# The last and first product blocks around each norm done by half of the tokens, with the first two in turns at every tile

## The chip, the cores and the metric

One core of one Trainium2 chip runs the kernel. The metric is the device time of one execution in microseconds; lower is better. Of the kernel before there are three timed runs and one profiled execution.

## The reference

The input x is 1024 tokens of 1024 features in float32. Two residual layers follow, each with a modulation that comes from a condition vector c, and then a gated feed-forward part and a final norm. Cut to what matters here:

```python
def rms_norm(x, g, eps):
    xf = x.astype(jnp.float32)
    y = xf * lax.rsqrt(jnp.mean(xf * xf, axis=-1, keepdims=True) + eps)
    return (y * g.astype(jnp.float32)).astype(x.dtype)

def adaln_pre_norm(x, c, g, w_mod, b_mod):
    mod = jax.nn.silu(c) @ w_mod + b_mod
    shift, scale, gate = jnp.split(mod, 3, axis=-1)
    h = rms_norm(x, g, NORM_EPS) * (1.0 + scale[:, None, :]) + shift[:, None, :]
    return h, gate
```

The mixers are, in order, a short convolution with gates; a dilated attention of 8 heads with rotary embedding, which takes its weights from one matrix of 8 x 8 blocks; and in the second layer a latent attention with an index. The ffn is a gated, depthwise convolved product. A norm over all 1024 features stands between each two of these stages and at the end, so nothing of the next stage can begin for a token before every output block of the stage before is there for that token.

## The kernel before

x stays on the chip transposed, as `x[P, KD=8, T=1024]`: 8 tiles of 128 features by 1024 tokens. The tokens are worked in two halves h of 512. A product block n is a weight block of up to 8 tiles of 128x128; for each half it takes 24 matmuls, since every float32 operand is split into a high and a low part (`w_hi`, `w_lo`, `h_hi`, `h_lo`) and three of the four products are made (L1289, the loop over `((w_hi, hi), (w_hi, lo), (w_lo, hi))`). `mul n h k0 k1` is the step that issues the tiles k0 to k1 of it.

Weights come by SyncE's DMA queue into `w_raw`, a ring of 3 blocks (`load_next`), and are split by ScalarE (`w_hi`, L2031) and then GpSimd (`w_lo`, L2356) into 2 slots. `hand_on` adds the split of the next block. So block n+2 can only be split when the product of block n over both halves is through. The modulations (`mod_g`: GpSimd L2364, L2367 twice, L2371) take raw blocks of the same ring, between the weights that `weight_items` lists.

One list of steps, made by a planner class in Python, is walked by every engine; each engine issues in that order what belongs to it. The order inside a stage is written out by hand in methods: `product` (one block, both halves), `product_pair` (two blocks: half 0 of both, then half 1 of both), and for the 8 heads of `dilated` a calendar of things that are due at a turn.

Around a norm the order is the same each time: the output blocks of the stage (`out`: VectorE L1671 adds the product into x, ScalarE squares it at L2048, VectorE L1610 sums the squares), then for both halves `token_sums` (TensorE L1337, a product with ones), `root` (ScalarE L2067, VectorE L1616), `spread` (VectorE L1637 makes 4 diagonal blocks, TensorE L1344 spreads them over the partitions into PSUM), and 16 tiles of `norm_high` (VectorE L1646, ScalarE L2083 or L2079 and L2081) and `norm_low` (VectorE L1652 for even tiles, GpSimd L2376 for odd ones). Those are in `modulated_norm`, `norm_half` and `between`. Then the first two blocks of the next stage come in a `product_pair`. After the dilated stage `between` spreads two factors for each half and also makes the normed first residual (`first_norm`, VectorE L1811, 16 tiles) before that pair. At the end `end` takes the halves one after the other: sums, root, spread, 8 `last_norm` (VectorE L2010), 32 transposes (TensorE L1544), evictions (VectorE L2018, ScalarE L2348), stores.

At the entry of head 0 of the dilated stage the cosine, sine and mask tables are loaded by SyncE behind `x_park`, a 4 MB write of x; the table's first readers are the rope evictions (VectorE L1718, ScalarE L2128 and L2129 to swap halves, VectorE L1724 and L1729).

## Time and profile before

| | us |
|---|---|
| median of 3 runs | 3074.36 (3073.88 to 3078.52) |
| profiled execution | 3080.3 |
| its span in the trace | 3078.5 |
| TensorE busy | 2826.4 (92%), 13053 matmuls |
| VectorE busy | 1421.9 (46%) |
| ScalarE busy | 1107.7 (36%) |
| GpSimd busy | 991.5 (32%) |
| mean granted TensorE clock | 0.956 |

TensorE is busy for most of the span, and the chain of work that ended last is at TensorE for 76% of it, at VectorE for 11%. Of TensorE's idle time in front of products (75.2 us at L1289 with the high parts) 47.9 us ended with GpSimd's `w_lo`. A busy time counts a matmul's whole passage and matmuls overlap; the spacing of their starts is what one costs.

### The profile page before, as it was taken

Reading aid. Unit: us, or ns where it says so; the run is one execution under the profiler, and the core shown is the slowest. Engines: PE = TensorE matmul, PEld = TensorE weight load, DVE = VectorE, ACT = ScalarE, POOL = GpSimd, SP = SyncE. Lnnn points to the kernel's source line nnn. Section 1 sums busy time; section 2 is a strip of 40 time slices with the busy share of each in tenths; the row PEclk is TensorE's granted clock in tenths of the full one; section 3 lists DMA queues with packets and bytes.
Section 4 is the critical chain, followed back from the end, with each engine's and each line's share of the span. In section 5 each row is a group of like instructions: output and inputs, shape, how many; then the busy total and the mean of one; then the engine's idle time right before and its main releaser. Section 6 shows DMA issues by size and latency. Waiting matters only on the chain.

```text
span 3078.5 us, 33756 instructions
## 1 busy us (share of the span) xinstructions
PE 2826.4 (92%) x13053; PEld 2274.7 (74%) x13053; DVE 1421.9 (46%) x2742; ACT 1107.7 (36%) x2075; POOL 991.5 (32%) x669
## 2 busy tenths in 40 slices
PE   5999999599999999999979998678898999999998
PEld 4777877488787887888867755446686888888886
DVE  5444444446454464453544467979524211212224
ACT  5111112344344433443443557854524212122122
POOL 2222232354434344343422444231223323233231
PEclk7999999899999999999989998899999999999998
DMA  5332332322222222222221220000111111111111
GB/s 201 89 82 69 83 96 62 106 70 69 57 65 61 57 69 57 57 69 57 62 77 41 73 60 14 8 1 1 62 48 35 42 55 52 45 55 37 55 40 68
DMA packets 302777, 185.22 MB, mean 60 GB/s; under 512 B 11742, under 2 KB 296986, under 8 KB 301338
## 3 DMA queue, kind: packets, MB, share of 16 engines
q1 hardware_dynamic: 301466, 178.88, 19.9%
q10 hardware_dynamic: 1152, 4.19, 0.4%
q8 instruction: 103, 1.69, 0.2%
q14 instruction: 56, 0.46, 0.0%
HBM read 169.77 MB, written 13.28 MB: 59 GB/s over the span
## 4 chain that ended last, share of the span: by engine, by line
PE 76%; DVE 11%; issue 3%; POOL 3%; ACT 3%; DMA 2%; SPq 1%; DVEq 0%; POOLq 0%; ACTq 0%
PE psum L1289 64%; PE psum L1405 3%; PE psum L1354 2%; DVE top_t L1872 2%; DVE work_t L1874 2%; DMA w_raw_t<-in_conv_w_in 1%; POOL w_lo_t L2356 1%; PE psum L1383 1%; PE psum L1527 1%; DVE w_raw_t L1589 1%; PE psum L1422 1%; PE psum L1497 1%; PE psum L1344 1%; DVE w_raw_t L1586 1%; SPq L2455 1%
## 5 line engine op out<-in xcount | busy, mean ns | idle before, releaser
L1289 PE MATMUL psum<-h_hi_t,w_hi_t 128*128 128x512 f32 x2576 | 1048.6, 407 | 75.2 <-POOL w_lo_t L2356 47.9
L1289 PE MATMUL psum<-h_hi_t,w_lo_t 128*128 128x512 f32 x2576 | 1018.5, 395 | 0.0
L1289 PE MATMUL psum<-h_lo_t,w_hi_t 128*128 128x512 f32 x2576 | 1017.4, 395 | 0.0
L2356 POOL TENSOR_TENSOR w_lo_t<-w_raw_t,w_hi_t 128x1024 fp32r<-128x1024 f32 (+4 forms) x223 | 484.0, 2170 | 1639.2 <-ACT w_hi_t L2031 1639.2
L1289 PEld LDWEIGHTS psum<-h_hi_t,w_hi_t 128*128 128x128 f32 x2576 | 492.8, 191 | 189.0 <-issue 55.8
L1289 PEld LDWEIGHTS psum<-h_hi_t,w_lo_t 128*128 128x128 f32 x2576 | 491.7, 191 | 107.4
L1289 PEld LDWEIGHTS psum<-h_lo_t,w_hi_t 128*128 128x128 f32 x2576 | 492.8, 191 | 98.1 <-issue 0.5
L2031 ACT ACTIVATE w_hi_t<-w_raw_t 128x1024 fp32r<-128x1024 f32 (+4 forms) x223 | 211.5, 949 | 525.0 <-DMA w_raw_t<-in_conv_w_in 245.2
L1671 DVE SCALAR_TENSOR_TENSOR x_t<-psum,mod_t,x_t 128x512 f32<-128x512 f32 x128 | 95.9, 750 | 304.9 <-PE psum L1289 304.8
L2147 ACT ACTIVATE prob_t<-prob_t,stat_t 128x256 f32<-128x256 f32 (+2 forms) x192 | 88.2, 460 | 241.3 <-DVE stat_t L1753 241.3
L1718 DVE TENSOR_TENSOR rot_t<-psum,cos_t 128x512 f32<-128x512 f32 x96 | 66.1, 689 | 209.8 <-PE psum L1289 191.8
L1289 PE MATMUL psum<-f_hi_t,w_hi_t 128*128 128x512 f32 x352 | 136.9, 389 | 0.0
L1289 PE MATMUL psum<-f_lo_t,w_hi_t 128*128 128x512 f32 x352 | 136.9, 389 | 0.0
L1289 PE MATMUL psum<-f_hi_t,w_lo_t 128*128 128x512 f32 x352 | 136.9, 389 | 0.0
L1995 DVE TENSOR_SCALAR f_cv_t<-u_pad_t,par_b_t 128x1024 f32<-128x1024 f32 x22 | 16.6, 753 | 234.5 <-ACT u_pad_t L2330 234.5
L1507 PE MATMUL psum<-x_t,q_t 128*128 128x512 f32 (+3 forms) x192 | 84.1, 553 | 44.3 <-DVE w_stat_t L1965 28.5
L1724 DVE TENSOR_TENSOR swp_t<-swp_t,sin_t 128x512 f32<-128x512 f32 x96 | 69.4, 723 | 102.2 <-ACT swp_t L2129 101.8
L2128 ACT ACTIVATE swp_t<-psum 64x512 f32<-64x512 f32 x96 | 57.1, 594 | 162.1 <-DVE rot_t L1718 161.7
L1729 DVE TENSOR_TENSOR qk_t<-rot_t,swp_t 128x512 f32<-128x512 f32 x96 | 113.2, 1179 | 3.3
L1793 DVE TENSOR_SCALAR prob_t<-prob_t,share_t 128x256 f32<-128x256 f32 (+2 forms) x192 | 112.5, 637 | 0.0
L2367 POOL TENSOR_TENSOR w_raw_t<-w_raw_t 128x512 f32<-128x512 f32 x96 | 105.6, 1100 | 7.5
L1405 PEld LDWEIGHTS psum<-prob_t_t,v_tok_t 128*128 128x128 f32 (+1 forms) x768 | 97.8, 191 | 9.8 <-issue 2.8
(260 smaller groups left out, 3904.3 us busy)
## 6 DMA issues: line engine op xcount, KB each, us to landing
w_raw_t<-in_dil_w_in SPq DMA_DIRECT2D x64, 512.0 KB, 4.3
w_raw_t<-in_ada_w SPq DMA_DIRECT2D x48, 512.0 KB, 5.6
w_raw_t<-in_f_w_in SPq DMA_DIRECT2D x44, 512.0 KB, 3.8
w_raw_t<-in_conv_w_in SPq DMA_DIRECT2D x32, 512.0 KB, 4.5
w_raw_t<-in_w_mod SPq DMA_DIRECT2D x32, 512.0 KB, 5.6
w_first_t<-in_w_mod SPq DMA_DIRECT2D x8, 1024.0 KB, 14.0
x_park<-x_t SPq DMA_DIRECT2D x2, 4096.0 KB, 12.0
x_t<-x_park SPq DMA_DIRECT2D x16, 512.0 KB, 6.1
```

What stands on the lines that cost most here:

```text
L1289: done = e.matmul(bank_of(room), wp[:, s, k, :], ap[:, k, half_of(h)], start=(k == 0 and i == 0), stop=(k == kt - 1 and i == 2))
L1405: done = e.matmul(to, v_tok[g][0:n, ch, :], prob_t[0:n, j % 2, s, q0:q0 + n_q], start=(s == 0 and j in (0, 2)), stop=(j == BUNDLES - 1 and ...
L1507: done = e.matmul(bank_of(room)[:, a0:z0], q_all[:, hd, i * P:(i + 1) * P], k_all[:, hd, a0:z0], start=True, stop=True)
L1671: e.scalar_tensor_tensor(out=x[:, d, half_of(h)], in0=bank_of(room), scalar=mod[:, gate_col:gate_col + 1], in1=x[:, d, half_of(h)], op0=AL ...
L1718: e.tensor_tensor(rot[:, b % 2, :], bank_of(room), cos[:, half_of(h)], ALU.mult).then_inc(*up("rope_cos", gi, j, h))
L1724: e.tensor_tensor(sines, sines, sin[:, half_of(h)], ALU.mult).then_inc(*up("rope_sin", gi, j, h))
L1729: e.tensor_tensor(to, cosines.rearrange("p (i c) -> p i c", c=r), sines.rearrange("p (i c) -> p i c", c=r), ALU.add).then_inc(*up("qk", gi ...
L1793: e.tensor_scalar(row, row, share[:, g, t:t + 1], None, ALU.mult).then_inc(*up("p", hd, j))
L2031: e.activation(w_hi[:, s, 0:kt, :], w_raw[:, n % RAW, 0:kt, :], ACT.Copy).then_inc(*up("w_hi", n))
L2147: e.activation(row, row, ACT.Exp, bias=stat[:, hd % 2, 2, c:c + 1], scale=D_SCALE, accum_out=stat[:, hd % 2, 1, c:c + 1]).then_inc(*up("p_ ...
L2356: e.tensor_tensor(w_lo[:, s, 0:kt, :], w_raw[:, n % RAW, 0:kt, :], w_hi[:, s, 0:kt, :].bitcast(F32), ALU.subtract).then_inc(*up("w_lo", n))
L2367: e.tensor_tensor(block[:, 0:k, :], block[:, 0:k, :], block[:, k:2 * k, :], ALU.add).then_inc(*up("mod_tree_g", c, k))
```

## The change

- Each stage's last two output blocks (`last_pair`) are computed half 0 of both first, then half 1. The sums, root and spread of half 0 are put between tiles of half 1.
- `first_pair` normalises half 0 (9 steps) around the `out` of the last block's half 1, hands on the second block of the next stage between steps 3 and 4, and then lets the first two blocks of that stage take turns at every tile, with half 1's sums before tile 3 and its spread before tile 6. Then half 1 is normalised and multiplied in the same turns.
- `evict_pair` is the second part of the old `product_pair`. After the dilated stage, `spread dil 0` of both halves and the 16 `first_norm` tiles come behind the evictions of the first pair.
- In head 0 of the dilated stage the list of weights and modulations has another order; the tables are loaded after the last conv product, ahead of `x_park`, and `x_park` waits only for x.
- At the end ScalarE makes `x_g`, x times the final gain, with each output block. The transposes take `x_g`; the root's factor is applied in the evictions. `last_norm` and the last spreads are gone.

```diff
         if hd == 0:
-            items += ropes[:2] + mods[:2]
-        for n in range(2 if hd == 0 else 0, 2 * G_RATES):
-            items += [ropes[n], mods[n]]
+            items += ropes[:3] + mods[:2] + [ropes[3]] + mods[2:4] + [ropes[4], mods[4], ropes[5], mods[5]]
...
+    def last_pair(self, ring, source, tag):
...
+        for at in range(2 * kt + 1):
+            j, k = divmod(at, kt)
+            if at == 4:
+                self.norm_sums(tag, 0)
+            if tag != "ffn3" and at == min(2 * kt, 12 if tag == "dil" else 10):
+                room = self.norm_spread(tag, 0)
+            if at == 2 * kt:
+                break
...
+            self.add("mul", blocks[j], 1, k, k + 1, rooms[j], source)
+            if at == kt - 1:
+                self.slot_free[self.slot[blocks[0]]] = ("product", blocks[0], 1)
+                if tag != "ffn3":
+                    self.hand_on()
+                    self.load_all()
...
+    def first_pair(self, ring, tag, left, gain_col, shift_col):
...
+        for k in range(3):
+            steps[k]()
+        self.add("out", tag, KD - 1, n_out, 1, room_out)
+        steps[3]()
+        self.after_product("out", (tag, KD - 1), 1)
+        self.hand_on()
+        self.load_all()
...
+        steps[4]()
+        for k in range(KD):
+            if k == 3:
+                self.norm_sums(tag, 1)
+            if k == 6:
+                room = self.norm_spread(tag, 1)
+            if k < 4:
+                steps[5 + k]()
+            for n in blocks:
+                mul(n, 0, k, k + 1)
+        for step in self.norm_steps(tag, 1, gain_col, shift_col, which, room):
+            step()
+        for k in range(KD):
+            for n in blocks:
+                mul(n, 1, k, k + 1)
...
-                    modulation(6 * KD + 6 * hd + 2 * g + n)
+
+                    for c in (2 * g + n,) if hd else ((), (), (0, 1), (2, 3), (4,), (5,))[2 * g + n]:
+                        modulation(6 * KD + 6 * hd + c)
...
+    def latent(self):
+        ring, src = self.all_rooms, ("h", "dil")
+        opened = self.first_pair(ring, "dil", self.left, 2 * KD, 6 * KD)
+        self.add("enter_latent")
+        self.evict_pair(opened[0], [("lat_c", (0,)), ("lat_c", (1,))], opened[1])
+        rooms = [self.spread("dil", 0, h, ("x_first", h, KD - 1)) for h in range(NH)]
         for h in range(NH):
             for k in range(KD):
-                self.add("first_norm", h, k, rooms_r[h])
+                self.add("first_norm", h, k, rooms[h])
...
+                elif kind == "x_g":
+                    d, h = a
+                    q.wait_ge(*at("x_out", "ffn3", d, h))
+                    e.activation(x_g[:, d, half_of(h)], x[:, d, half_of(h)], ACT.Copy, scale=par("g_final_2", d)).then_inc(*up("x_g", d, h))
```

ScalarE around the norm into the dilated stage, before: L2031 with 1024 elements is the `w_hi` of the next stage's first and second block, L2048 are squares, L2067 the root.

```order
L2031 ACTIVATE w_hi_t<-w_raw_t 128x512
L2048 ACTIVATE norm_wide_t<-x_t 128x512 x2
L2031 ACTIVATE w_hi_t<-w_raw_t 128x1024
L2048 ACTIVATE norm_wide_t<-x_t 128x512 x2
L2031 ACTIVATE w_hi_t<-w_raw_t 128x1024
L2067 ACT_TABLE_LOAD
L2067 ACTIVATE factor_t<-psum,eps_t 128x4 x2
L2083 ACTIVATE h_hi_t<-norm_wide_t,mod_t 128x512
```

and now (L2104 is `w_hi`, L2121 squares, L2140 the root, L2159, L2155 and L2157 the norm's high parts):

```order
L2104 ACTIVATE w_hi_t<-w_raw_t 128x1024
L2121 ACTIVATE norm_wide_t<-x_t 128x512
L2140 ACT_TABLE_LOAD
L2140 ACTIVATE factor_t<-psum,eps_t 128x4
L2159 ACTIVATE h_hi_t<-norm_wide_t,mod_t 128x512
L2155 ACTIVATE norm_wide_t<-norm_wide_t,mod_t 128x512
L2157 ACTIVATE h_hi_t<-norm_wide_t 128x512
L2159 ACTIVATE h_hi_t<-norm_wide_t,mod_t 128x512
L2155 ACTIVATE norm_wide_t<-norm_wide_t,mod_t 128x512
L2157 ACTIVATE h_hi_t<-norm_wide_t 128x512
L2121 ACTIVATE norm_wide_t<-x_t 128x512
L2104 ACTIVATE w_hi_t<-w_raw_t 128x1024
```

The split of the second block stood ahead of the root; now it stands behind the high parts of tiles 0, 1, 2 and 3 of half 0 (L2159 for an even tile, L2155 and L2157 for an odd one) and a square.

TensorE at the entry of the latent stage, before: the sums and all 4 spreads, then the pair's first matmul.

```order
L1289 MATMUL psum<-h_lo_t,w_hi_t 128x512
L1289 MATMUL psum<-h_hi_t,w_lo_t 128x512
L1337 MATMUL psum<-ones_t,norm_acc_t 128x1 x16
L1344 MATMUL psum<-norm_wide_t,ones_t 128x512 x4
L1289 MATMUL psum<-h_hi_t,w_hi_t 128x512
L1289 MATMUL psum<-h_lo_t,w_hi_t 128x512
```

and now, behind the last tile of the pair (three matmuls) and ahead of the third block's first:

```order
L1367 MATMUL psum<-h_hi_t,w_hi_t 128x512
L1367 MATMUL psum<-h_lo_t,w_hi_t 128x512
L1367 MATMUL psum<-h_hi_t,w_lo_t 128x512
L1422 MATMUL psum<-norm_wide_t,ones_t 128x512 x2
L1367 MATMUL psum<-h_hi_t,w_hi_t 128x512
L1367 MATMUL psum<-h_lo_t,w_hi_t 128x512
```

Two of the four spreads (L1422) moved from in front of the pair to behind it, where they wait for the diagonal blocks that VectorE makes after the pair's evictions.

ScalarE in head 0, now: the swaps of the rope evictions (L2204, L2205) ahead of the split of the fourth block (L2104, the last row); the third block's split stands ahead of all of them.

```order
L2204 ACTIVATE swp_t<-psum 64x512
L2205 ACTIVATE swp_t<-psum 64x512
L2223 ACT_TABLE_LOAD
L2223 ACTIVATE prob_t,stat_t<-prob_t,stat_t 128x192
L2223 ACTIVATE prob_t,stat_t<-prob_t,stat_t 128x256
L2204 ACTIVATE swp_t<-psum 64x512
L2205 ACTIVATE swp_t<-psum 64x512
L2104 ACTIVATE w_hi_t<-w_raw_t 128x1024
```

Before, the third and the fourth block's splits stood together behind the first four evictions:

```order
L2128 ACTIVATE swp_t<-psum 64x512
L2129 ACTIVATE swp_t<-psum 64x512
L2031 ACTIVATE w_hi_t<-w_raw_t 128x1024 x2
L2128 ACTIVATE swp_t<-psum 64x512
L2129 ACTIVATE swp_t<-psum 64x512
```

The fourth block's split now stands behind six evictions, with exponentials (L2223) of the first scores among them.

## Rows read from the trace of the kernel before

**Rows 1.** Windows view: us, then busy (count) of PE, PEld, DVE, ACT, POOL, then clock
```profile
576.75:658.15 81.40, 54.86 (x228) 44.77 (x228) 34.81 (x64) 25.71 (x52) 37.03 (x26) 0.83 0.30 87
...
600.40:605.00 4.60, 4.55 (x11) 3.62 (x12) 0.00 (x0) 0.00 (x0) 4.37 (x5) 0.50 0.02 4
```

**Rows 2.** The timeline, TensorE, conv1 into head 0; columns: start, us, engine, line, operation
```profile
540.54 0.39 PE L1289 MATMUL psum<-y_hi_t,w_lo_t 128*128 128x512 f32 x1
...
550.96 0.47 PE L1289 MATMUL psum<-h_hi_t,w_hi_t 128*128 128x512 f32 x1 [0.77 <-DVE h_lo_t L1652]
...
576.52 0.39 PE L1289 MATMUL psum<-h_hi_t,w_lo_t 128*128 128x512 f32 x1
...
600.45 0.77 PE L1289 MATMUL psum<-h_hi_t,w_hi_t 128*128 128x512 f32 x1 [23.53 <-POOL w_lo_t L2356]
...
617.65 0.50 PE L1289 MATMUL psum<-h_hi_t,w_hi_t 128*128 128x512 f32 x1 [3.01 <-POOL w_lo_t L2356]
```

**Rows 3.** The timeline, VectorE, ScalarE and GpSimd, the norm after conv1
```profile
540.96 0.75 DVE L1671 SCALAR_TENSOR_TENSOR x_t<-psum,mod_t,x_t 128x512 f32<-128x512 f32 x1
...
548.52 1.41 DVE L1646 SCALAR_TENSOR_TENSOR norm_wide_t<-x_t,gain_t,psum 128x512 f32<-128x512 f32 x2 [1.63 <-PE psum L1344]
...
549.31 0.72 ACT L2083 ACTIVATE h_hi_t<-norm_wide_t,mod_t 128x512 fp32r<-128x512 f32 x1 [4.25 <-DVE norm_wide_t L1646]
...
551.43 1.28 POOL L2376 TENSOR_TENSOR h_lo_t<-norm_wide_t,h_hi_t 128x512 fp32r<-128x512 f32 x1 [5.68 <-ACT h_hi_t L2081]
```

**Rows 4.** The timeline, the rope evictions and the weight and modulation work of head 0
```profile
588.15 0.68 DVE L1718 TENSOR_TENSOR rot_t<-psum,cos_t 128x512 f32<-128x512 f32 x1
...
591.44 0.68 DVE L1718 TENSOR_TENSOR rot_t<-psum,cos_t 128x512 f32<-128x512 f32 x1
...
614.12 1.06 ACT L2031 ACTIVATE w_hi_t<-w_raw_t 128x1024 fp32r<-128x1024 f32 x1 [16.39 <-DMA w_raw_t<-in_dil_w_in]
...
617.56 2.34 POOL L2364 TENSOR_TENSOR w_raw_t<-w_raw_t,silu_c_t 128x1024 f32<-128x1024 f32 x1
...
622.73 0.45 POOL L2371 TENSOR_TENSOR more_acc_t<-w_raw_t 128x128 f32<-128x128 f32 x1
```

**Rows 5.** The page, part 6: transfers of head 0's weights (count, size, us to landing)
```profile
w_raw_t<-in_dil_w_in SPq DMA_DIRECT2D x64, 512.0 KB, 4.3
```

**Rows 6.** The timeline, TensorE, ScalarE and VectorE, dilated into latent
```profile
1678.45 0.39 PE L1289 MATMUL psum<-h_hi_t,w_lo_t 128*128 128x512 f32 x1
...
1708.67 10.61 DVE L1811 SCALAR_TENSOR_TENSOR x_t<-x_t,par_a_t,psum 128x512 f32<-128x512 f32 x16
...
1718.26 0.39 PE L1289 MATMUL psum<-h_hi_t,w_hi_t 128*128 128x512 f32 x1
...
1718.45 0.60 ACT L2190 ACTIVATE q_t<-psum 128x512 f32<-128x512 f32 x1 [2.08 <-PE psum L1289]
```

**Rows 7.** The timeline, TensorE and ScalarE, attention into the ffn
```profile
2306.85 0.39 PE L1289 MATMUL psum<-h_hi_t,w_lo_t 128*128 128x512 f32 x1
...
2337.85 0.60 ACT L2330 ACTIVATE u_pad_t<-psum 128x512 f32<-128x512 f32 x1 [1.93 <-PE psum L1289]
...
2342.86 0.39 PE L1289 MATMUL psum<-h_hi_t,w_lo_t 128*128 128x512 f32 x1
...
2346.58 0.76 PE L1289 MATMUL psum<-h_hi_t,w_hi_t 128*128 128x512 f32 x1 [3.33 <-POOL w_lo_t L2356]
```

**Rows 8.** The timeline, TensorE and ScalarE, the end
```profile
3044.35 0.95 PE L1337 MATMUL psum<-ones_t,norm_acc_t 128*128 128x1 f32 x8
...
3069.81 4.50 PE L1544 MATMUL psum<-ident_t,x_t 128*128 128x128 f32 x25 [0.18 <-DVE x_t L2010]
...
3074.34 0.60 ACT L2348 ACTIVATE o_rows_t<-psum 128x512 f32<-128x512 f32 x1 [0.28 <-PE psum L1544]
```

**Rows 9.** The timeline, GpSimd: a modulation block with VectorE still
```profile
604.81 1.90 POOL L2364 TENSOR_TENSOR w_raw_t<-w_raw_t,silu_c_t 128x1024 f32<-128x1024 f32 x1
```

**Rows 10.** The page, part 5: VectorE's rope addition, mean ns of one
```profile
L1729 DVE TENSOR_TENSOR qk_t<-rot_t,swp_t 128x512 f32<-128x512 f32 x96 | 113.2, 1179 | 3.3
```

204 lines of the change are left out of this document (107 added, 97 removed).

## The prediction

> **What bounds the kernel now.** I read the page first: TensorE is busy 92% of the span, and the chain of waits is on it for 76%. So the change can win only where TensorE stands, and I went through its timeline for the four places that the change touches, then through ScalarE's, VectorE's and GpSimd's there.
>
> Matmuls start 0.227 us apart at full clock. After conv1 the last one starts at 540.54, the pair's first at 550.96 and the pair's last at 576.52 [rows 2]. Then come a wait of 23.53 us to 600.45 and one of 3.01 us to 617.65, both ended by GpSimd's `w_lo`. After such a wait TensorE runs at half clock: 600.40 to 605.00 shows clock 0.50 [rows 1]. I price that at 2.1 us after the long wait and 1.5 after the short one, which is half of the time in which matmuls stood at the doubled spacing. From the pair's end (576.75) to the end of the sixth rope block (658.15), 81.4 us, TensorE is busy 54.86 [rows 1]; less the half clock (3.6) that is 51.3 of work. After the dilated stage the last matmul starts at 1678.45 and the third block follows the pair at 1718.26 without a wait [rows 6]. After attention it is 2306.85, the pair ends with 2342.86 and a wait of 3.33 follows [rows 7]. At the end the last product ends about 3044.35; the last eviction starts at 3074.34 [rows 8] and the span closes at 3078.5.
>
> I count each place from **zero**, the end of half 0 of both last blocks, which is the same matmul work before and after. The other half of two blocks takes 5.45 us for conv1 (kt=4), 10.9 for the dilated and attention outputs (kt=8), 6.8 at the end (kt=5).
>
> **1. conv1 into dilated.** Before, the pair ends 35.8 after the last conv product, so at zero + 41.3. Now half 0's sums, root and spread run beside half 1. From the last matmul to the first norm tile (548.52) it was 7.8 us [rows 2, 3]; I take 8.1 after zero, since two blocks' `out` (0.75 each [rows 3]) now come together and one root, diagonal and spread falls away. The first matmul is then at 10.4 (548.52 to 550.96 is 2.4). But the second block's split now stands behind four tiles of the norm and a square (the order above). ScalarE needs 0.72 for a high part [rows 3] and VectorE 0.70 (1.41 for two) plus the low parts and one `out`; step by step that is some 6.6 us. ScalarE starts the split at 14.7, and from its start to the first matmul that uses it takes 3.53 (614.12 to 617.65 [rows 2, 4]), in which GpSimd must also get past `h_lo` tiles of 1.28 each [rows 3]: 18.2. With turns at every tile TensorE has made just three matmuls of the first block by then, and stands some 7 us; with turns at every four it would have had twelve. Then 93 matmuls (21.1), 2.0 of half clock, 1.3 for sums and spread between them, and some 1.6 for the first tile of half 1, whose norm begins only after the spread before tile 6: zero + 44.2. **Loss 2.9.**
>
> Then head 0. The 23.53 us go away, since the tables come early and the third block's split is not behind evictions. In its place come four waits. *Third block:* its slot is free only 0.7 before the pair's end (the turns end both blocks together; before, half 1 of the second block, 5.45, lay behind it), so 3.53 - 0.7 + 0.3 of hand-over = 3.1, and 1.5 of clock. *Fourth block:* its split is behind six evictions. These come 3.29 apart (588.15, 591.44 [rows 4]); the sixth one's swaps are done at about 18.6 after the pair, `w_lo` at 22.1, the third block ends at 15.1: 7.0, clock 1.8. *The first modulations' sums:* two modulations stand on GpSimd behind that `w_lo`, 5.62 each (617.56 to 623.18 [rows 4]), which TensorE asks for in the middle of the block: 2.5. *Fifth block:* split behind an eviction again, 5.8, clock 1.5. *Sixth block:* its raw slot is loaded only after two modulations, then 4.3 of transfer [rows 5] and 3.5 of split, beside 10.9 of two raw modulations and with the 12.8 of the running block taken off, walked to 4.5, clock 1.5. Sum 29.3 with clock; before 23.53 + 2.1 + 3.01 + 1.5 = 30.1. **Gain 0.8.**
>
> **2. Dilated into latent.** Before, the pair ended at 39.6 after the last product [rows 6], zero + 50.5. Now the split waits as above; with second sums and two roots `w_lo` comes at 21.8 (a stand of 7.4 and 2.0 of clock), and by the same steps the pair ends at 48.1. Gain 2.4. But two of the spreads moved behind the pair (the order above), and TensorE can't pass them. The last product has to be copied (0.60 [rows 6]) and squared, as four of them on ScalarE, with a split of 1.06 [rows 4] between; VectorE then adds, makes two diagonals of 0.7 and TensorE spreads twice. I walk that to 9.2 after the pair, and 0.4 of clock, where before it was 0. The 16 `first_norm` tiles (10.61 [rows 6]) leave the way in front of the pair's evictions; they were beside products, so nothing is won by it. **Loss 7.2.**
>
> **3. Attention into ffn.** Before 36.0 after the last product, zero + 46.9. Now a stand of 6.5 and 2.0 of clock for the second block, end at 45.3: gain 1.6. Behind the pair, the split of the third block stood behind the convolution of `u`: from the copy at 2337.85 to TensorE's next matmul at 2346.58 are 8.73 us [rows 7]. The copy came 5.45 before the pair's end; now 0.7 before it, so the wait grows from 3.5 (2343.09 to 2346.58) to 8.25, with 0.5 more clock. **Loss 3.7.**
>
> **4. The end.** Before, zero + 41.0 (34.15 after the last product). Now no factor is needed for a transpose. 24 transposes, the sums, 40 transposes at 0.18 (4.50 for 25 [rows 8]) and one last eviction and store (3078.5 less 3074.94, 3.6) make zero + 24.4, and a stall of 1.4 for the last block's split, since half 0 of it comes at once: 25.8. `x_g` adds 16 copies to ScalarE, 0.6 to 0.7 each, under products; if it were the bound there it would cost 16 x 0.7 = 11, but ScalarE is busy 36% of the time. **Gain 15.2.**
>
> Nothing else is changed in count but the 16 `last_norm` and two diagonals and spreads at the end. Sum: -2.9 + 0.8 - 7.2 - 3.7 + 15.2 = **2.2 us faster**. Against the profiled execution (3080.3) that is 3078.1; the median of three runs is 5.9 lower, so 3074.36 - 2.2 = 3072.2. About 0.2% (6.1 us) is what a measurement of this kernel can tell from no change.
>
> **A rule against the trace.** The waits of 3.01 and 3.33 us were each followed by matmuls at doubled spacing, 0.77 and 0.76 long [rows 2, 7], clock 0.50, that is 1.2 GHz in place of 2.4 [rows 1]. After conv1 the first matmul came after ten idle us with 0.47 at full spacing [rows 2]. So the clock does not always fall. The Trainium skill, page "TensorE: Matmul & The Clock Gate", section "HAM oscillation — how this bites in real kernels", says that a kernel whose array idles for a few microseconds in every turn begins each turn throttled and pays each time. By that rule all nine waits of the sum are paid; by the 550.96 row those at the pairs are not. The sum follows the rows with the waits most like them, and pays.
>
> **Rivals.**
> *A, the waits of head 0 stay small (0.22).* If the fourth and fifth blocks stall 3.0 each, as the row at 617.65, in place of 7.0 and 5.8, some 7 to 8 us come back: 3064. For: before, the order with one modulation a block gave only 3.01, and evictions 3.29 apart are no bound beside two in a block of about 12.8 (51.3 over four). Against: the order puts the split behind the sixth eviction.
> *B, the clock holds (0.10).* As after conv1 before. Then 2.0 at three pairs and the 1.5, 1.8, 1.5, 1.5, 0.4, 0.5 come back, 13.2 in all: 3059. Against: rows 1.
> *C, slower (0.20).* The modulations in head 0 now come in twos, and where VectorE works GpSimd's first product takes 2.34 against 1.90 while VectorE is still [rows 4, 9] and VectorE's rope addition takes 1179 ns in the mean [rows 10], where the same number of elements takes the rope product 0.68 [rows 4]. If both stretch, each of the six modulations is 1.0 longer and the evictions ahead of the fourth, fifth and sixth splits 1.5 each: about 10 us on a chain that already sets TensorE's start, 3082. It decides from the point at which more than 8.3 us come on top of the sum. The Trainium skill, page "SBUF — State Buffer", section "Who interferes with whom", says that a VectorE instruction with two SBUF inputs contends with GpSimd's reads; the rows agree in direction.
> *D, it does not do what it says:* the order shows the moves, so I give it nothing.
>
> **How the numbers follow.** The forecast (0.48) has a range of its own of 3067 to 3077, by 5 us of error in the walks of the four places. With A and C at their sides the range is 3062 to 3082: it leaves out B and half of C. Faster by over 0.2% (under 3068.2): A and B, 0.32. Within: 0.48. Slower (over 3080.5): C, 0.20.
>
> **What would show it.** TensorE stands 6 to 8 us after exactly three matmuls at the start of three pairs, ended by `w_lo`; no wait for tables in head 0, but waits of 3, 7, 6 and 4 us; some 9 us in front of the two late spreads in latent, ended by VectorE's diagonal; 8 us in front of ffn's third block; the tail after the last product 19 long against 34. It is wrong if the pairs start without a stand, or if head 0 takes over 5 us more or less than before.

## The result and the profile after

| | before | changed |
|---|---|---|
| median of 20 runs, us | 3078.28 (3073.88 to 3084.09) | 3085.48 (3080.56 to 3096.89) |
| profiled execution, us | 3080.3 | 3085.94 |
| its span, us | 3078.5 | 3084.1 |

The ratio is 1.0030 (95% interval 1.0022 to 1.0038): **the change makes the kernel some 9 us slower** by the ratio (the two medians lie 7.2 apart), where I had forecast 2 us faster. Of the 13.3 us between the forecast of 3072.2 and 3085.48, 3.9 are the kernel before itself: its median of 20 runs is 3078.28, where that of the three known runs was 3074.36. The spread between runs of one kernel goes with the mean granted clock that each shows: the changed kernel's run of 3081.19 us has 0.961, that of 3096.89 has 0.952.

The page of the changed kernel: the span, TensorE's busy time, the chain that ended last by engine, and the group of the high products with its idle time in front.

```profile
span 3084.1 us, 33745 instructions
...
PE 2819.3 (91%) x13049; PEld 2274.0 (74%) x13049; DVE 1417.3 (46%) x2724; ACT 1118.1 (36%) x2091; POOL 989.9 (32%) x669
...
PE 76%; DVE 10%; POOL 4%; issue 4%; ACT 3%; DMA 2%; SPq 1%; POOLq 0%; ACTq 0%; DVEq 0%
...
L1367 PE MATMUL psum<-h_hi_t,w_hi_t 128*128 128x512 f32 x2576 | 1057.0, 410 | 83.1 <-POOL w_lo_t L2433 60.8
```

TensorE's idle time in front of the high products is 83.1 us, of it 60.8 ended by `w_lo`; in the kernel before it was 75.2 and 47.9. So 13 us of waits for split weights were added. Where, the timeline of TensorE says. Around conv1 and in head 0 (start, us, engine, line, operation, and in brackets the idle time and what ended it):

```profile
543.48 0.77 PE L1367 MATMUL psum<-h_hi_t,w_hi_t 128*128 128x512 f32 x1 [2.48 <-DVE h_lo_t L1729]
...
550.76 0.77 PE L1367 MATMUL psum<-h_hi_t,w_hi_t 128*128 128x512 f32 x1 [5.67 <-POOL w_lo_t L2433]
...
580.38 0.47 PE L1367 MATMUL psum<-h_hi_t,w_hi_t 128*128 128x512 f32 x1 [3.06 <-POOL w_lo_t L2433]
...
602.16 0.77 PE L1367 MATMUL psum<-h_hi_t,w_hi_t 128*128 128x512 f32 x1 [6.86 <-POOL w_lo_t L2433]
...
624.33 0.76 PE L1367 MATMUL psum<-h_hi_t,w_hi_t 128*128 128x512 f32 x1 [5.99 <-POOL w_lo_t L2433]
...
640.98 0.47 PE L1367 MATMUL psum<-h_hi_t,w_hi_t 128*128 128x512 f32 x1 [1.82 <-POOL w_lo_t L2433]
```

In the last pairs and first pairs behind the dilated stage (TensorE, then VectorE's diagonals for the late spreads):

```profile
1679.67 1.83 PE L1422 MATMUL psum<-norm_wide_t,ones_t 128*128 128x512 f32 x2 [2.80 <-DVE norm_wide_t L1715]
...
1692.65 0.76 PE L1367 MATMUL psum<-h_hi_t,w_hi_t 128*128 128x512 f32 x1 [6.83 <-POOL w_lo_t L2433]
...
1727.21 3.75 PE L1422 MATMUL psum<-norm_wide_t,ones_t 128*128 128x512 f32 x4 [8.03 <-DVE norm_wide_t L1715]
...
1724.24 3.42 DVE L1715 TENSOR_TENSOR norm_wide_t<-ident_t,factor_t 128x512 f32<-128x512 f32 x2
```

Behind attention and into the ffn:

```profile
2320.88 1.34 PE L1422 MATMUL psum<-norm_wide_t,ones_t 128*128 128x512 f32 x2 [3.51 <-DVE norm_wide_t L1715]
...
2334.58 0.77 PE L1367 MATMUL psum<-h_hi_t,w_hi_t 128*128 128x512 f32 x1 [6.22 <-POOL w_lo_t L2433]
...
2368.20 0.77 PE L1367 MATMUL psum<-h_hi_t,w_hi_t 128*128 128x512 f32 x1 [8.08 <-POOL w_lo_t L2433]
```

And the end, the last transposes and the last eviction:

```profile
3072.43 4.57 PE L1622 MATMUL psum<-ident_t,x_g_t 128*128 128x128 f32 x40
...
3077.04 0.69 ACT L2425 ACTIVATE o_rows_t<-psum,factor_t 128x512 f32<-128x512 f32 x1 [0.19 <-PE psum L1622]
```

The answers to [rows 2] are the rows of conv1: no wait for tables, but a stand of 5.67 us behind three matmuls, then 3.06, 6.86, 5.99 and 1.82. To [rows 6]: three waits, 2.80, 6.83 and 8.03, where the kernel before has one of 3.71 ahead of its spreads and two of about 1 us for `h_lo`. To [rows 7]: 3.51, 6.22 and 8.08 against 1.54, 2.16 and 3.33. To [rows 8]: the last product is through at 3069.0 and the span ends 15.1 us later, where it was 34.2.

The clock at the four places (windows view: us, busy of PE, PEld, DVE, ACT, POOL, clock, then DMA):

```profile
546.00:552.00 6.00, 1.24 (x3) 1.07 (x4) 3.76 (x4) 4.17 (x7) 3.73 (x2) 0.50 0.02 6
...
552.00:558.00 6.00, 6.00 (x22) 4.80 (x21) 2.16 (x3) 2.01 (x3) 2.86 (x3) 0.59 1.09 420
...
1680.50:1687.00 6.50, 5.32 (x17) 3.62 (x15) 4.64 (x7) 3.12 (x5) 1.30 (x1) 0.78 0.08 24
...
1692.60:1699.00 6.40, 6.35 (x24) 5.26 (x24) 3.95 (x5) 3.31 (x5) 3.36 (x3) 0.66 0.35 82
...
1727.20:1731.00 3.80, 3.79 (x5) 1.74 (x6) 2.17 (x4) 0.00 (x0) 0.00 (x0) 0.50 0.12 35
```

Half clock follows each stand: 0.50 in the first row and for the late spreads, 0.59 and 0.66 behind the second block's wait. Behind the waits of 3.06 (580.38) and 1.82 (640.98) the first matmul still takes 0.47, but the clock falls too, 1.1 and 1.6 us later:

```profile
581.30:582.30 1.00, 1.00 (x4) 0.72 (x4) 0.81 (x2) 0.15 (x1) 0.00 (x0) 0.50 0.60 154
...
642.90:643.90 1.00, 1.00 (x4) 0.72 (x4) 1.00 (x1) 0.00 (x0) 0.92 (x2) 0.50 0.00 0
```

At the end it is the other way round. The kernel before, then the changed one, in the last transposes:

```profile
3070.00:3074.00 4.00, 4.00 (x24) 4.00 (x24) 1.83 (x4) 1.73 (x3) 0.00 (x0) 0.62 0.45 181
...
3072.00:3077.00 5.00, 5.00 (x46) 4.76 (x45) 4.70 (x9) 3.86 (x7) 0.00 (x0) 1.00 0.84 333
```

**Four stretches** make the comparison, each from one event of TensorE to the same event in the other trace: *head* from the last modulation's sums in conv (494.71 before, 489.78 now) to the first score sheet's transpose (712.33, 709.82); *latent* from the `w_lo` wait of the dilated outputs (1611.29, 1608.87) to the first spread of the c norm (1763.96, 1776.62); *ffn* from the first attention output (2217.18, 2230.51) to the third block (2346.58, 2368.20); *end* from there to the span's end. They leave out stretches in which the two programs are alike; of these the one ahead of *head* was 4.9 us shorter in the changed kernel's trace, and lies between 489.2 and 495.5 in all sixteen traces, of either kind: it is noise and no part of the change. The spans of the two profiled executions so differ by 5.6, the four stretches by 9.8.

| us | head | latent | ffn | end | sum |
|---|---|---|---|---|---|
| before | 217.6 | 152.7 | 129.4 | 731.9 | 1231.6 |
| changed | 220.0 | 167.8 | 137.7 | 715.9 | 1241.4 |
| forecast of the difference | +2.1 | +7.2 | +3.7 | -15.2 | -2.2 |
| difference | +2.4 | +15.1 | +8.3 | -16.0 | +9.8 |

How far one trace can be trusted: the changed kernel, e3, e4 and e7 below have the same program in *head* and read 220.0, 220.3, 217.8 and 219.2; the changed kernel and e6 have the same in *latent*, 167.8 and 166.7; the changed kernel, e6 and e3 in *ffn*, 137.7, 137.7 and 136.3. So a difference of 1 to 2.5 us in one stretch is not told from noise.

### The profile page after: what moved, and what is told of

Its sections match the earlier page's. It is cut to its first block, busy times and chain, and to the rows that moved or that the text cites. A ratio compares the mean times of both kernels' runs of the same rounds, so it can differ in the third digit from the quotient of the medians.

```text
span 3084.1 us, 33745 instructions
## 1 busy us (share of the span) xinstructions
PE 2819.3 (91%) x13049; PEld 2274.0 (74%) x13049; DVE 1417.3 (46%) x2724; ACT 1118.1 (36%) x2091; POOL 989.9 (32%) x669
## 4 chain that ended last, share of the span: by engine, by line
PE 76%; DVE 10%; POOL 4%; issue 4%; ACT 3%; DMA 2%; SPq 1%; POOLq 0%; ACTq 0%; DVEq 0%
PE psum L1367 64%; PE psum L1483 3%; PE psum L1432 2%; DVE top_t L1949 2%; POOL w_lo_t L2433 2%; DVE work_t L1951 2%; DMA w_raw_t<-in_conv_w_in 1%; PE psum L1461 1%; PE psum L1605 1%; DVE w_raw_t L1667 1%; PE psum L1575 1%; ACT w_hi_t L2104 1%; PE psum L1500 1%; DVE w_raw_t L1664 1%; POOL work_t L2482 1%
## 5 line engine op out<-in xcount | busy, mean ns | idle before, releaser
L1367 PE MATMUL psum<-h_hi_t,w_hi_t 128*128 128x512 f32 x2576 | 1057.0, 410 | 83.1 <-POOL w_lo_t L2433 60.8
L2104 ACT ACTIVATE w_hi_t<-w_raw_t 128x1024 fp32r<-128x1024 f32 (+4 forms) x223 | 211.6, 949 | 522.7 <-DMA w_raw_t<-in_conv_w_in 240.1
L2223 ACT ACTIVATE prob_t<-prob_t,stat_t 128x256 f32<-128x256 f32 (+2 forms) x192 | 88.2, 460 | 248.1 <-DVE stat_t L1830 248.1
L2204 ACT ACTIVATE swp_t<-psum 64x512 f32<-64x512 f32 x96 | 57.1, 595 | 149.0 <-DVE rot_t L1795 148.6
```

The lines of the kernel that those rows point to most:

```text
L1367: done = e.matmul(bank_of(room), wp[:, s, k, :], ap[:, k, half_of(h)], start=(k == 0 and i == 0), stop=(k == kt - 1 and i == 2))
L2104: e.activation(w_hi[:, s, 0:kt, :], w_raw[:, n % RAW, 0:kt, :], ACT.Copy).then_inc(*up("w_hi", n))
L2223: e.activation(row, row, ACT.Exp, bias=stat[:, hd % 2, 2, c:c + 1], scale=D_SCALE, accum_out=stat[:, hd % 2, 1, c:c + 1]).then_inc(*up("p_ ...
```

## The experiments

Each was timed in rounds with the kernel before on the same chip; the ratio is to that. "Changed" is the kernel of the diff. The stretches are read from each one's trace as above.

**Turns at every four tiles** (e1_fours). The sums, the spread and the norm's steps stay at the same matmul.

```diff
+        turns = [(n, k) for k0 in (0, 4) for n in blocks for k in range(k0, k0 + 4)]
...
-            for n in blocks:
-                mul(n, 0, k, k + 1)
+            mul(n, 0, k, k + 1)
```

> As the changed kernel, but a stage's first two blocks take turns at every four tiles, with sums, spread and norm steps at the same matmul as before. Theory (the turns uncover the wait for the second block's w_lo): the stands of 5.67, 6.83 and 6.22 us shrink by nine matmuls each (2 us at full clock, 3.9 at half), and the waits of the third block (3.06 in the dilated stage, 8.08 in the ffn) by 2.0 each, since the first block ends twelve matmuls before the pair's end and not three: 10 to 16 us less than the changed kernel, ratio to the kernel before 0.998 to 1.000. Rival (the loss is in the late spreads and the early spread, not in the turns): under 4 us, ratio over 1.001.

Measured: 1.0035 (1.0023 to 1.0048), no better than the changed kernel. Head 217.1, latent 164.9, ffn 138.5: 5.1 less in all by one trace, which the ratio doesn't confirm. The third block's waits did shrink by 2.0, as expected, from 3.06 to 1.06 and from 8.08 to 6.06. The stands did not go; they moved to another tile. TensorE of e1_fours in its first pair and behind it:

```profile
554.79 0.79 PE L1366 MATMUL psum<-h_hi_t,w_hi_t 128*128 128x512 f32 x1 [4.13 <-POOL h_lo_t L2452]
...
581.59 0.47 PE L1366 MATMUL psum<-h_hi_t,w_hi_t 128*128 128x512 f32 x1 [1.06 <-POOL w_lo_t L2432]
```

and GpSimd there:

```profile
550.72 2.35 POOL L2432 TENSOR_TENSOR w_lo_t<-w_raw_t,w_hi_t 128x1024 fp32r<-128x1024 f32 x1 [3.03 <-ACT w_hi_t L2103]
...
553.03 2.96 POOL L2452 TENSOR_TENSOR h_lo_t<-norm_wide_t,h_hi_t 128x512 fp32r<-128x512 f32 x2
```

TensorE now uses the first block's tiles 0 to 2 and then waits 4.13 us for `h_lo` of tile 3, because GpSimd makes the `w_lo` that was put ahead of it (550.72, 2.35 us) first. In the changed kernel the same two instructions stand in the same order; there the first is waited for. ScalarE's split, GpSimd's `w_lo` and then `h_lo` in the changed kernel:

```profile
547.15 1.04 ACT L2104 ACTIVATE w_hi_t<-w_raw_t 128x1024 fp32r<-128x1024 f32 x1
...
548.27 2.35 POOL L2433 TENSOR_TENSOR w_lo_t<-w_raw_t,w_hi_t 128x1024 fp32r<-128x1024 f32 x1 [3.03 <-ACT w_hi_t L2104]
...
550.58 1.75 POOL L2453 TENSOR_TENSOR h_lo_t<-norm_wide_t,h_hi_t 128x512 fp32r<-128x512 f32 x1
```

So the turns are not what costs; both the theory and the rival of this run were too simple, and the ratio went the rival's way.

**The second block's split ahead of the norm** (e2_split_first).

```diff
+        self.hand_on()
+        self.load_all()
         steps = self.norm_steps(tag, 0, gain_col, shift_col, which, room)
...
         self.after_product("out", (tag, KD - 1), 1)
-        self.hand_on()
-        self.load_all()
```

> As the changed kernel, but the second block's split is handed on ahead of the first norm step of half 0, in place of behind step 3. Theory: w_lo is there 3.5 us after the last product of the stage before, ahead of the first norm tile or with it, so the stands of 5.67, 6.83 and 6.22 go, and with them most of the half clock behind each (15 matmuls at twice the spacing, about 3 us each); the first tile comes about 1 us later: 20 to 26 us less than the changed kernel, ratio 0.994 to 0.997. Rival: w_lo now delays GpSimd's low parts of the odd norm tiles, so TensorE stands at tile 1 or 3 instead: under 8 us less, ratio over 1.000.

Measured: 1.0012 (1.0002 to 1.0022). Head 211.6, which is 8.5 less than changed; latent 168.3 and ffn 136.7, almost nothing. TensorE of e2_split_first: the first matmul, the third block in head 0, and the first pair in latent.

```profile
543.28 0.77 PE L1367 MATMUL psum<-h_hi_t,w_hi_t 128*128 128x512 f32 x1 [2.47 <-DVE h_lo_t L1729]
...
573.77 0.77 PE L1367 MATMUL psum<-h_hi_t,w_hi_t 128*128 128x512 f32 x1 [3.06 <-POOL w_lo_t L2433]
...
1683.52 0.76 PE L1367 MATMUL psum<-h_hi_t,w_hi_t 128*128 128x512 f32 x1 [4.27 <-DVE h_lo_t L1729]
```

At conv1 there is no stand between 543.28 and 573.77. From the first matmul to the third block it is 30.5 us against 36.9: 5.67 of stand are gone, but only 0.7 of half clock, since 14 matmuls still go at doubled spacing behind the wait of 2.47, where the changed kernel has 18. The other 2.1 of the 8.5 lie ahead of the first matmul and behind the third block. In latent the wait of 6.83 for `w_lo` has become one of 4.27 for `h_lo`, and ScalarE shows why:

```profile
1679.35 1.06 ACT L2104 ACTIVATE w_hi_t<-w_raw_t 128x1024 fp32r<-128x1024 f32 x1 [10.04 <-PE psum L1367]
...
1680.31 0.71 ACT L2159 ACTIVATE h_hi_t<-norm_wide_t,mod_t 128x512 fp32r<-128x512 f32 x1
```

The split waits on ScalarE for the last product (10.04 idle), and the norm's high parts of half 0, which in the changed kernel ran at 1682.33, beside the last products, are queued behind it. At conv1 the spread comes behind the last product anyway, so nothing was held. The theory holds at one place of three.

**The late spreads ahead of the evictions** (e3_spreads_ahead).

```diff
         self.add("enter_latent")
+        rooms = [self.spread("dil", 0, h, ("x_first", h, KD - 1)) for h in range(NH)]
         self.evict_pair(opened[0], [("lat_c", (0,)), ("lat_c", (1,))], opened[1])
-        rooms = [self.spread("dil", 0, h, ("x_first", h, KD - 1)) for h in range(NH)]
```

> As the changed kernel, but the two spreads for the first norm in latent stand ahead of the evictions of the first pair, not behind them; first_norm itself stays behind. Theory: the diagonals are made beside the pair's products, the wait of 8.03 us goes and the spreads run at full clock: 9 to 11 us less than the changed kernel, ratio 0.9995 to 1.0002. Rival (the third block's split or the copies are what holds TensorE there, and the spread hides it): a wait for w_lo of 3 to 6 us takes its place, gain under 5 us, ratio over 1.001.

Measured: 1.0006 (0.9997 to 1.0016). Latent 160.6, 7.2 less than changed, and the other stretches alike (220.3, 136.3, 715.7). The 8.03 us are gone, and the four matmuls of the spreads take 1.88 us in place of 3.75; behind the spreads is what they had covered, the third block's `w_lo`:

```profile
1724.82 0.47 PE L1367 MATMUL psum<-h_hi_t,w_hi_t 128*128 128x512 f32 x1 [2.41 <-POOL w_lo_t L2433]
```

The theory holds, and 2.41 us of the rival are there too.

**Half 0's spread behind the last product** (e4_spread_last).

```diff
-            if tag != "ffn3" and at == min(2 * kt, 12 if tag == "dil" else 10):
+            if tag != "ffn3" and at == 2 * kt:
```

> As the changed kernel, but the spread of half 0 in the last pair stands behind all of half 1's products, as it does at conv1, in place of behind tile 12 or 10. Theory: the waits of 2.80 and 3.51 us for the diagonal inside the last pair go, and the half clock behind them (some 15 matmuls each, 3 us); all that waits for the last product comes earlier: 8 to 13 us less than the changed kernel, ratio 0.999 to 1.0005. Rival: the spread is on the path to the first norm tile and the wait moves behind the last product: no gain, ratio 1.002 to 1.004.

Measured: 1.0013 (1.0005 to 1.0022). Latent 165.7 (2.1 less), ffn 134.3 (3.4 less). The first norm tile now comes a little later and costs a wait of its own at the first matmul, which had none; TensorE in latent:

```profile
1683.96 0.47 PE L1367 MATMUL psum<-h_hi_t,w_hi_t 128*128 128x512 f32 x1 [2.47 <-DVE h_lo_t L1729]
...
1691.85 0.76 PE L1367 MATMUL psum<-h_hi_t,w_hi_t 128*128 128x512 f32 x1 [6.96 <-POOL w_lo_t L2433]
```

That is 5.5 us less in the two stretches and about 5 by the two ratios, in the theory's direction and short of its size (8 to 13); the two intervals just touch at 1.0022.

**All four** (e5_all).

> The four edits together: turns at every four tiles, the second block's split ahead of the norm, the two late spreads ahead of the evictions, and half 0's spread behind half 1's products. Theory (the early split fails after the dilated and attention stages only because the early spread leaves TensorE idle and at half clock there, and with fours the third block's split comes 2 us sooner): the losses add up: 8 us at conv1, 7 + 4 after the dilated stage, 4 to 6 after attention, 22 to 26 us less than the changed kernel, ratio to the kernel before 0.9945 to 0.9965. Rival (a wait for the first low part takes the place of each wait that goes, as the one of 4.27 us did with the early split): 12 to 16 us less, ratio 0.998 to 0.9995.

Measured: 0.9933 (0.9921 to 0.9945), better than expected. Head 212.9, latent 153.2, ffn 130.5, end 715.2: 7.1, 14.5, 7.2 and 0.7 less than changed, 29.5 in all. The parts of the four alone (8.5 at head; 7.2 + 2.1 in latent; 3.4 + 1.0 in the ffn) don't make that: with the spread last, the early split no longer holds a norm that could have begun. The ffn of the next run agrees: only e2's and e4's edits act there, and it is 7.0 less than changed, where the two alone make 4.4. TensorE of e5_all, the third block in head 0, the first pair of latent, the third block of the ffn:

```profile
573.19 0.47 PE L1366 MATMUL psum<-h_hi_t,w_hi_t 128*128 128x512 f32 x1 [1.06 <-POOL w_lo_t L2432]
...
1676.92 0.47 PE L1366 MATMUL psum<-h_hi_t,w_hi_t 128*128 128x512 f32 x1 [3.08 <-DVE h_lo_t L1728]
...
2337.99 0.77 PE L1366 MATMUL psum<-h_hi_t,w_hi_t 128*128 128x512 f32 x1 [6.05 <-POOL w_lo_t L2432]
```

**The same with turns at every tile** (e10_three_tiles): e5_all without e1's edit.

> e5_all, but with the changed kernel's turns at every tile in place of every four: this is what the turns cost where nothing stands in front of the second block. Theory (GpSimd or VectorE set the pace of the tiles, and turns at every tile feed TensorE six matmuls a tile, 1.4 us, against 1.1 to 1.2 us that a tile takes): half 0 runs without waits between tiles, but the third block waits 2 us more twice (3.06 against 1.06, 8.1 against 6.05), so e5_all plus 3 to 5 us, ratio 0.9943 to 0.9952. Rival (the turns are worth nothing either way): ratio 0.9930 to 0.9937.

Measured: 0.9948 (0.9930 to 0.9965). Head 211.1, latent 155.5, ffn 130.7. The waits for the third block are 3.06 and 8.08 again, and one of 2.10 for the spread before tile 6 appears in latent. The turns cost some 5 us by the two ratios, but the interval overlaps that of e5_all, and the three stretches together are only 0.7 longer: that the turns cost anything is not settled.

**The fourth rope block's split behind the fourth eviction** (e6_fourth_split).

```diff
                     self.evict_pair(opened[0], [("rope", (0, n)) for n in range(2)], opened[1])
+                    while self.n_split <= 85:
+                        self.hand_on()
```

> As the changed kernel, but the split of the fourth rope block of head 0 is handed on behind the fourth rope eviction, not behind the sixth. Theory (the evictions ahead of the split on ScalarE set the 6.86 us): the wait becomes 0 to 2 us, the modulations follow earlier on GpSimd: 5 to 9 us less by the end of head 0, ratio 0.9995 to 1.0015. Rival (the raw slot's load or GpSimd's modulations set the chain): the 6.86 shrinks but the next waits (5.99, 1.82) grow by as much, under 2 us in all, ratio 1.0025 to 1.0035.

Measured: 1.0018 (1.0009 to 1.0027). Head 215.6, 4.4 less (and 2.2 less than the lowest of the four traces with the changed kernel's head). The 6.86 us are gone, a wait for the modulation is there in its place, and the fifth block's wait stays:

```profile
604.98 0.98 PE L1400 MATMUL psum<-ones_t,mod_acc_t 128*128 128x1 f32 x4 [3.20 <-POOL mod_acc_t L2450]
...
621.01 0.76 PE L1369 MATMUL psum<-h_hi_t,w_hi_t 128*128 128x512 f32 x1 [6.00 <-POOL w_lo_t L2435]
```

**The third block's split ahead of the evictions** (e7_third_split).

```diff
-        if roles[0][0] == "rope":
-            self.look_ahead()
+        self.look_ahead()
```

> As the changed kernel, but the third block's split is handed on ahead of a pair's evictions in every stage, not in the dilated one alone. Theory (ffn's third block waits 8.08 us because its split is behind the taps and the activation on ScalarE): that wait falls to 3 to 4 us, in latent the 8.03 of the spreads grows by 1 at most: 3 to 5 us less, ratio 1.001 to 1.002. Rival (the copies delayed by the split hold the first products' rooms or the taps): no gain, ratio 1.0025 to 1.0035.

Measured: 1.0032 (1.0019 to 1.0044), but the profiled execution took 3077.44 us, the fastest of its seven, where the median is 3088.23; they show mean clocks from 0.952 to 0.958. In the profile the ffn's wait is 3.06:

```profile
2361.76 0.47 PE L1366 MATMUL psum<-h_hi_t,w_hi_t 128*128 128x512 f32 x1 [3.06 <-POOL w_lo_t L2432]
```

and the stretch is 131.3, 6.4 less. Trace and median disagree here. Put on top of e5_all it is clearer (**e11_all_third**):

> e5_all with the third block's split ahead of a pair's evictions, the fourth rope block left where the change has it. Theory: ffn's wait of 6.05 becomes about 1 and TensorE keeps its clock: 5 to 8 us less than e5_all, ratio 0.9908 to 0.9918. Rival (as e7's median said, nothing is won): ratio 0.993 to 0.994.

Measured: 0.9918 (0.9903 to 0.9933), ffn 127.0 against 130.5: the edit is worth 3.5 us there, and 4.6 by the two ratios, whose intervals overlap.

**All of it** (e8_both_and_all): e5_all with the two splits.

> e5_all with the fourth rope block's split behind the fourth eviction and the third block's split ahead of a pair's evictions. Theory: the 6.87 us of head 0 becomes a wait of some 3 for the modulations' sums (3 to 4 us less), ffn's 6.05 becomes about 1 (5 less and its half clock, 6 to 8 in all): 9 to 12 us less than e5_all, ratio to the kernel before 0.9895 to 0.9910. Rival (the third split ahead delays the copies, and e7's median, which did not fall, is the truth): ratio 0.992 to 0.9935.

Measured: 0.9906 (0.9888 to 0.9924), 3046.98 us. Head 204.4, latent 152.8, ffn 126.7, end 713.9.

**The end alone** (e9_end_alone): the kernel before with the ffn's last pair, `x_g` and the new `end`, and the old norms.

> The kernel before with the change's last pair of the ffn, x_g and the end, and nothing else of it. Theory (the place-by-place reading): 19 us less behind the last product, 3 more ahead of it, so 14 to 17 us less than the kernel before, ratio 0.9945 to 0.9955. Rival (the gain at the end hangs on what runs before it, or x_g on ScalarE slows the last group): under 10 us, ratio over 0.997.

Measured: 0.9941 (0.9929 to 0.9954), 3059.01 us, 18 less than before by the ratio. Its end stretch is 716.7; the other three are 217.1, 152.8 and 129.3, as before.

**The tables and the end** (e12_tables_end): e9_end_alone and

```diff
+                elif kind == "load_rope":
+                    q.wait_ge(*at("product", out_items["conv1"], 1))
...
                 elif kind == "enter_dilated":
-                    q.wait_ge(*at("product", out_items["conv1"], 1))
-                    q.wait_ge(*at("h_lo_v", "conv1", 1, KD - 2))
-                    q.wait_ge(*at("h_lo_g", "conv1", 1, KD - 1))
+                    q.wait_ge(*at("x_out", "conv1", KD - 1, 1))
                     e.dma_start(x_park, x[:, :, :]).then_inc(*landed("park", "dil"))
```

with `load_rope` (the four table transfers) added ahead of the norm.

> e9_end_alone with the rope tables loaded right after the last conv product, ahead of x_park, and the norms, pairs and head 0's order as before. Theory (only the tables held the 23.4 us; the third block's split then still waits behind four evictions of 3.29): the wait falls to 15 to 17 us, 6 to 8 us less than e9_end_alone, ratio 0.991 to 0.9925. Rival (the evictions begin beside the pair and are half done by its end): the wait falls to 8 to 11 us, ratio 0.989 to 0.9905.

Measured: 0.9889 (0.9870 to 0.9908), 3041.52 us; head 201.7. TensorE, the third block and the one after it:

```profile
585.41 0.77 PE L1346 MATMUL psum<-h_hi_t,w_hi_t 128*128 128x512 f32 x1 [7.72 <-POOL w_lo_t L2414]
...
602.58 0.79 PE L1346 MATMUL psum<-h_hi_t,w_hi_t 128*128 128x512 f32 x1 [3.64 <-POOL w_lo_t L2414]
```

The wait of 23.53 us [rows 2] is 7.72: the rival was right, and a little short. The first eviction starts at 569.73, 7.8 us before the pair's end, and two of the four have their swaps done by then. That is 16 us less in *head* than before, and 18 less than in the changed kernel.

**With the third split ahead too** (e14_tables_end_third): e7's edit on e12.

> e12_tables_end with the third block's split ahead of a pair's evictions in every stage. Before, half 1 of the second block (5.45 us) lies behind the first block's last product, and from that a split needs 3.5: the waits for w_lo behind the ffn's pair (3.33) and in head 0 go, if the split is early. In head 0 the third block is not the next item but stands behind two modulations, and stays. Theory: 3 to 5 us less than e12_tables_end, ratio 0.9870 to 0.9882. Rival (nothing to win, the copies are delayed by as much): ratio 0.9885 to 0.9895.

Measured: 0.9876 (0.9861 to 0.9891), 3039.02 us. The wait of 3.33 us for the ffn's third block is gone. It has the lowest ratio here, though not clear of e12's, and no norm in it is split by halves.

**TensorE at work inside the stands** (e13_filled): the changed kernel with 14 matmuls more in each of three places.

```diff
+                        if n in seconds and h == 0:
+                            for _ in range(14):
+                                e.matmul(bank_of(room), w_hi[:, plan.slot[n - 1], 0, :], hi[:, 0, half_of(h)], start=True, stop=True)
                         q.wait_ge(*at(*low_ready(n)))
```

> The changed kernel with 14 more matmuls ahead of the wait for the second block's w_lo at each of the three pairs, into the room that the block's own first product then overwrites. The stands themselves can't get shorter. Theory (the half clock behind the stand is a cost of its own, 15 matmuls at twice the spacing, 3.2 us a pair): TensorE is at full clock from the second block's first product or a few matmuls after it, 6 to 10 us less than the changed kernel, ratio 0.9998 to 1.001. Rival (the clock stays down whatever stands there, since the fillers too run at half clock): no gain, ratio 1.0025 to 1.0035.

Measured: 1.0036 (1.0024 to 1.0049), no gain. In the trace, TensorE in the first pair (the fillers, the second block's first product) and the window behind:

```profile
547.43 5.50 PE L1368 MATMUL psum<-h_hi_t,w_hi_t 128*128 128x512 f32 x14
...
553.24 0.50 PE L1373 MATMUL psum<-h_hi_t,w_hi_t 128*128 128x512 f32 x1 [0.31 <-POOL w_lo_t L2439]
...
552.00:558.00 6.00, 5.69 (x29) 4.52 (x29) 3.89 (x4) 3.39 (x6) 4.25 (x4) 1.00 0.70 240
```

The clock is at 1.00 (2.4 GHz) right from the second block, where the changed kernel's same window shows 0.59. From the pair's first matmul to the third block's it is 34.0 us against 36.9. In latent the way from the last pair's spread to the third block is 1.9 shorter, but 1.6 of that lie at the spread, which has no filler and ran at full clock in this trace (1.10 us in place of 1.83). The fillers there end 3.67 us before the wait does, and 2.97 in the ffn: the second block's first matmul takes 0.50, and doubled spacing begins about 1 us later all the same. So the fillers kept the clock at one place of three, where they filled the stand to 0.31. The profiled execution is 3.4 us shorter; the median of five is not. The mean clocks of its runs are 0.955 to 0.959. Behind the third block's wait of 3.06 it has 15 matmuls at doubled spacing where the changed kernel has 8; whether a clock that is won is lost elsewhere was not found.

## Why the prediction was wrong

**Head** came out as forecast, +2.4 against +2.1, in part by luck. Read by parts, the pair ends at zero + 45.3 (44.2 forecast), so 3.9 later than before and not 2.9; from there to the end of the stretch 2.9 are won and not 0.8; and 1.5 more lie ahead of zero, where I had nothing. Stand 5.67 (some 7 forecast), waits 3.06 (3.1), 6.86 (7.0), 5.99 (5.8) and 1.82 (4.5). The last one was too large by 2.7 and the clock behind the stand too small: 15 matmuls took 6.4 us in place of 3.4, 3.0 and not 2.0. The 2.5 us for the first modulations' sums did not come at all: GpSimd makes these modulations in 4.5 us each (the first from 601.98 to 606.52), not 5.62. The working "with turns at every four it would have had twelve" was a wrong reading: e1 shows that TensorE would have stood at tile 3 of the first block. I counted GpSimd's queue for the weights, and not for the tile that is queued behind them.

**The end** was right in its sum, -16.0 against -15.2, and e9 has it alone. Its terms were not: the tail behind the last product is 15.1 and not 19, 19.1 less than before, and the rest of the stretch is 3.1 longer, of which 1.1 is a wait for `w_lo` and the rest is not assigned. I had priced a transpose at 0.18, read where the clock was down (0.62); the 64 of them now run at 1.00, 0.11 each. Behind the last eviction it is 6.4 us to the end of the span, not 3.6. So part of what the new end gains is the clock.

**Latent** failed, +15.1 against +7.2, in two steps. The first is "the pair ends at 48.1, gain 2.4": the walk left out that the spread of half 0, put behind tile 12, asks for its diagonal before it can be there. TensorE stands 2.80 us *inside* the last pair, comes back at half clock, and the last product, for which the second block's split waits, comes later by both. VectorE's queue says why the diagonal (the last row) is late:

```profile
1672.29 0.17 DVE L1707 TENSOR_TENSOR factor_t<-factor_t 128x4 f32<-128x4 f32 x1
...
1674.19 0.75 DVE L1748 SCALAR_TENSOR_TENSOR x_t<-psum,mod_t,x_t 128x512 f32<-128x512 f32 x1 [1.74 <-PE psum L1367]
...
1675.87 3.06 DVE L1688 TENSOR_TENSOR norm_acc_t<-norm_acc_t,norm_wide_t 128x512 f32<-128x512 f32 x2 [0.92 <-ACT norm_wide_t L2121]
...
1678.85 0.68 DVE L1715 TENSOR_TENSOR norm_wide_t<-ident_t,factor_t 128x512 f32<-128x512 f32 x1
```

The factor is there at 1672.5. But `last_pair` adds the other block's `out` for half 1 and its squares ahead of the spread, so the diagonal comes 6.4 us later. In the ffn's pair it is the same (`out` 2316.05, sum 2317.72, diagonal 2320.05). No run moves the diagonal ahead of that `out`; e4, which puts the spread later, takes the wait out and bears out that it costs, and e5 and e10 show with e2's edit how much hangs on it. The second is the late spreads, "9.2 after the pair, and 0.4 of clock": the wait behind them was forecast well, 8.03, but both spreads and the third block's first matmul run at half clock (3.75 us for the two, window 0.50), so the third block starts 11.0 us behind the pair. That price stood in the kernel before: its spreads at 1686.80 also take 3.75 us, at clock 0.50. e3 took 7.2 back.

**Ffn** failed by the first step again: +8.3 against +3.7, with a wait of 3.51 inside the last pair. The 8.08 us behind the pair were forecast as 8.25.

**The sum** so failed by one missing wait at two places (2.80 and 3.51 us, with 1.7 us of half clock behind each, as their spread and the next five and eight matmuls show) and by half clock on two spreads. Of latent's 7.9 us beyond the forecast 4.2 lie in the pairs (`w_lo` at zero + 25.9 and not 21.8, the pair's end at 52.3 and not 48.1), 1.3 behind the pair (11.0 against 9.6), and 2.4 outside what I walked, 1.4 of them ahead of zero, where 13 matmuls went at half clock behind one wait (1608.87) and 8 before. Of the ffn's 4.6 the pairs have 5.2 (end at 50.5 and not 45.3); the 0.5 of clock that I had put behind the third block's wait falls outside the stretch. Against a sum of -2.2 that was made of terms of 15 and more, such an error decides the sign. My range of 5 us for the walks was too narrow for a sum of so many waits, each with its own clock.

**The rivals.** A (head 0 stays small) did not come: 6.86 and 5.99. B (the clock holds) did not come: in the changed kernel TensorE is at half clock behind all twelve waits shown above, within a microsecond behind ten and 1.1 and 1.6 us late behind the other two. Two readings in the prediction misled here. The wait of 3.01 us was not followed by a matmul of 0.77: the row says 0.50 [rows 2], and doubled spacing begins at 619.39, 1.7 us later. And TensorE was not idle for ten us after conv1: it made sums and four spreads there, at half clock,

```profile
546.00:550.00 4.00, 3.56 (x4) 1.18 (x4) 2.30 (x4) 0.69 (x2) 0.00 (x0) 0.50 0.45 131
```

so the clock had been paid before 550.96 and was back by then. C (slower through contention of GpSimd and VectorE) had the right sign and the wrong mechanism: *head*, where it should have been, is as forecast, and the first modulations in twos have products of 1.89 and 1.90 us (601.98, 606.52), as with VectorE still [rows 9], not longer ones. So in the changed kernel the clock came out by the rule of the Trainium skill (page "TensorE: Matmul & The Clock Gate", section "HAM oscillation — how this bites in real kernels"), that each such idle is paid again: by these rows it was paid behind all twelve. Other traces show exceptions: the same wait of 3.06 us in e4 (581.57), e10 (577.30) and e7 (2361.76) is followed by windows of 1.00 only. e13 agrees at its first place: with TensorE kept busy the next products are at full clock.

**What the change is worth.** Its end gives 18 us and its tables 16; the norms by halves with their turns take back more than that. e12 has the two good parts alone (0.9889), e8 has everything with six repairs (0.9906). The intervals overlap: repaired, the halves are worth about nothing, and as they stand in the change they and the new order of head 0 cost 43 us against e12 (3085.5 against 3041.5, with ratios of 1.0030 and 0.9889).

## What to carry to other kernels

Work that is put between products so as to be hidden must be put behind the time at which its operands are there: one instruction too early in an in-order queue stops everything, and whatever waits for the last product with it. That time is set by the queue of the engine that makes the operand, here VectorE's, with an `out` and its squares ahead of a diagonal whose factor was there 6 us before. When a piece is moved on one engine, walk the queue of every engine that serves it: with the split ahead of the norm a norm tile was late (4.27 in e2), with the split behind it the weight was (6.83). And before a large reordering is judged, run its small independent parts alone: here two of them, the end and the order of one table load, made 34 us, and the large part with six repairs added nothing to them.

## What the runs showed of the hardware

That TensorE can be kept busy into a better clock: 14 matmuls at half clock, in the 5.5 us ahead of a wait's end, were followed by full clock (1.00 in the next window), while without them the same window has 0.59; where 3.67 and 2.97 us of the stand were left, the clock fell all the same. That the length of a wait does not settle the clock behind it: behind the same wait of 3.06 us for the third block the clock stays at 1.00 in e4 and e10, falls after 1.1 us in the changed kernel, and is down from the first matmul (0.77 us) in e2 and e13. So the first matmul's length is not enough to read the clock by; the windows behind it are. And the runs of one kernel differ by up to 16 us with the mean granted clock (0.952 to 0.961), so that a place read from one trace can win 3 us that the medians don't show.
